# The middle stage of a hybrid attention layer as pairs of half-array matmuls

**Trace summary.** The page is one execution under the profiler, slowest core; times in us unless marked ns, Lnnn a source line. Parts: engine busy times, 40 slices in busy tenths (PEclk is TensorE's granted clock), DMA queues, the critical chain, the costliest instruction groups (busy, mean ns, idle before and its releaser), DMA issues.

```text
span 3942.7 us, 60713 instructions; the slowest of 8 cores (3920.0 to 3942.7 us)
## 1 busy us (share of the span) xinstructions
PE 3517.8 (89%) x19996; PEld 1622.2 (41%) x19996; DVE 1341.5 (34%) x2444; ACT 1999.1 (51%) x2581; POOL 710.2 (18%) x605
## 2 busy tenths in 40 slices
PE   1588788888669999999999999986499999999999
PEld 0233333333223333233333333322366677666765
DVE  1344344444313443434344343434121122111221
ACT  1155455564458888788887888850122222212221
POOL 3222211220001110101111010112022222222222
PEclk9899899999789999999999999998799999999999
DMA  9743526891140120101111010101610111111110
GB/s 144 101 76 69 96 42 89 126 142 60 35 158 32 34 70 22 60 33 44 45 37 70 17 60 28 44 33 65 229 54 33 49 54 54 36 51 49 54 53 23
DMA packets 153078, 253.43 MB, mean 64 GB/s; under 512 B 58960, under 2 KB 100560, under 8 KB 147920
## 3 DMA queue, kind: packets, MB, share of 16 engines
q1 hardware_dynamic: 84672, 203.41, 15.9%
q0 software_dynamic: 68112, 46.14, 10.2%
HBM read 217.00 MB, written 103.83 MB: 81 GB/s over the span
## 4 chain that ended last, share of the span: by engine, by line
PE 83%; DVE 5%; DMA 5%; issue 3%; ACT 2%; SPq 1%; POOL 1%; another core or an unknown queue 0%; DVEq 0%; POOLq 0%; ACTq 0%
PE PS L1094 37%; PE PS L1432 28%; PE PS L547 16%; DMA wm<-w_mod 1%; DMA wB<-w_in 1%; DVE ao L855 1%; DMA GF<-gf 1%; DMA AOA<-AOAd 1%; DVE ao L853 1%; PE PS L1141 0%; DVE bst L1236 0%; ACT LS L699 0%; ACT LS L698 0%; ACT RS L703 0%
## 5 line engine op out<-in xcount | busy, mean ns | idle before, releaser
L1176 ACT ACTIVATE P<-PS 128x1024 bf16<-128x1024 f32 x1152 | 1170.6, 1023 | 294.1 <-PE PS L1094 281.9
L1094 PE MATMUL PS<-P,VA 128*128 128x512 bf16 x2304 | 699.0, 385 | 12.0 <-DVE CO L1277 11.5
L1432 PE MATMUL PS<-h,W 128*128 128x256 bf16 x5120 | 567.4, 274 | 48.8 <-ACT rl L1482 29.6
L1432 PE MATMUL PS<-W,UT 128*128 128x512 bf16 x2560 | 555.8, 379 | 0.0
L1432 PEld LDWEIGHTS PS<-h,W 128*128 128x128 bf16 x5120 | 503.2, 98 | 113.9 <-issue 49.5
L691 ACT ACTIVATE PT<-PS 128x1024 bf16<-128x1024 f32 (+3 forms) x400 | 336.1, 843 | 410.8 <-PE PS L547 403.3
L1482 ACT ACTIVATE rl<-PS 128x512 f32<-128x512 f32 x320 | 190.8, 597 | 581.2 <-PE PS L1432 535.6
L1094 PE MATMUL PS<-QT,KTA 64*128 64x512 bf16 x2304 | 450.8, 388 | 11.7 <-DMA QT<-QTD 11.6
L1094 PE MATMUL PS<-h,wG 128*128 128x512 bf16 x1280 | 373.7, 384 | 16.2 <-DMA h<-HT 13.4
L1432 PEld LDWEIGHTS PS<-W,UT 128*128 128x128 bf16 x2560 | 250.5, 98 | 297.8
L1094 PEld LDWEIGHTS PS<-QT,KTA 64*128 64x128 bf16 x2304 | 110.5, 93 | 493.1 <-issue 489.8
(11 more groups left out here) (139 smaller groups left out, 3123.7 us busy)
## 6 DMA issues: line engine op xcount, KB each, us to landing
X<-x SPq DMA_DIRECT2D x40, 512.0 KB, 2.9
x<-X SPq DMA_DIRECT2D x20, 1024.0 KB, 7.0
xt<-xs SPq DMA_DIRECT2D x32, 512.0 KB, 4.0
xr<-xs SPq DMA_DIRECT2D x32, 512.0 KB, 4.2
ys<-x SPq DMA_DIRECT2D x32, 512.0 KB, 3.0
HT<-hT SPq DMA_DIRECT2D x10, 1024.0 KB, 7.2
h<-HT SPq DMA_DIRECT2D x10, 1024.0 KB, 5.9
HT<-hm SPq DMA_DIRECT2D x10, 1024.0 KB, 3.8
```

The costliest lines, as they stand in the source:

```text
L1094: return e.matmul(out, lhsT=l, rhs=r, start=first, stop=last, skip_group_check=True)
L1176: e.activation(out=P2[u % 3][:, :, :].rearrange("p h q -> p (h q)"), in_=PS[:, u % 2 * 1024:u % 2 * 1024 + 1024], func=AF.Exp, scale=0.125 ...
L1432: return e.matmul(out, lhsT=l, rhs=r, start=first, stop=last, skip_group_check=True)
```

**Old kernel.**

| quantity | value |
|---|---|
| median time of the kernel | 3956.43 us (3953.09 to 3959.76, 2 runs) |
| time of the profiled execution | 3944.2 us |
| its span on the slowest core | 3942.7 us |
| PE busy | 3517.8 us (89%) |
| PEld busy | 1622.2 us (41%) |
| ACT busy | 1999.1 us (51%) |
| DVE busy | 1341.5 us (34%) |
| POOL busy | 710.2 us (18%) |
| chain that ended last, PE at the middle stage's matmul line (L1094) | 37% of the span |
| granted TensorE clock, mean of each core | 0.954 to 0.961 |

**Computes.**

```python
def _block_attention(q, k, v):            # 8 query heads, 2 key heads of 64
    ...
        s = jnp.einsum('bqgrd,bkgd->bgrqk', qblk, k).astype(jnp.float32) * scale
        p = jax.nn.softmax(s, axis=-1).astype(v.dtype)
        return jnp.einsum('bgrqk,bkgd->bqgrd', p, v)
    ...

def _merge(a_o, b_o, ga, gb, w_br_a, w_br_b, w_out):
    m = jax.nn.sigmoid(ga) * (a_o @ w_br_a) + jax.nn.sigmoid(gb) * (b_o @ w_br_b)
    return m @ w_out

def _latent_layer(x, c, ctx_ak, ctx_av, ctx_bk, ctx_bv, lp):
    ...
    a_o = _block_attention(aq, jnp.concatenate([ctx_ak, ak], axis=1), jnp.concatenate([ctx_av, av], axis=1))
    b_o = _neighbourhood_attention(bq, bk, bv, ctx_bk, ctx_bv, nat_bias)
    x = x + g1 * _merge(a_o, b_o, ga, gb, w_br_a, w_br_b, w_out)
    h2 = _rmsnorm(x, n2) * (1 + sc2) + sh2
    return x + g2 * _mlp(h2, w1, w2)
```

**Patch.** A unit becomes one query head and two key tiles, so that the scores of one head fill both row halves of the array; the key halves of every second tile are exchanged in the first stage to make that possible. Each V matmul is split into two of 64 rows, which write two banks; VectorE adds the two banks once per head. The merge matmuls are split in the same way, and two outputs (both gates, both branches, both halves of O) are made at once: in the first half of a group each row half of the array serves one output, in the second half the other, with a wait between. All of these use four pairs of banks, handed out in turn; one tanh takes 1024 columns instead of 512. The buffers of exp results are four instead of three. A small simulation at build time, with fixed costs, sets the order of every engine. The Newton iteration for the inverse root keeps its eleven VectorE operations. The transposes T2 stay full-array, 16 to a piece.

```diff
--- before.py
+++ after.py
...
+ORDER2 = [8, 9, 0, 1, 2, 3, 4, 5, 6, 7]
+PIECES = {"G": 8, "B": 4, "O": 8, "T2": 1}
+N_UNIT = 8 * 8 * 18
+N_P2 = 4
...
+def merge_groups():
+
+    out = []
+    for n, m in enumerate(ORDER2):
+        prev = ORDER2[n - 1] if n else None
         for f in range(8):
-            group("GA", m, f)
-            group("BA", m, f)
+            out.append(("G", m, f))
             if f == 0 and prev is not None:
-                for s in range(4):
-                    group("O", prev, s, 0)
-                    if s:
-                        mark("X2", prev, s - 1)
-                    group("O", prev, s, 1)
-                    mark("X1", prev, s)
-            group("GB", m, f)
-            group("BB", m, f)
-            mark("MT", m, f)
-            if prev is not None and f == 0:
-                mark("X2", prev, 3)
-            if prev is not None and f in (2, 3, 4, 5):
-                group("T2", prev, f - 2)
-                if f == 5:
-                    mark("S2", prev)
-        mark("ME", m)
-    tail_from = starts[-1]
-    for s in range(4):
-        group("O", 7, s, 0)
-        if s:
-            mark("X2", 7, s - 1)
-        group("O", 7, s, 1)
-        mark("X1", 7, s)
-    mark("X2", 7, 3)
-    for q in range(4):
-        group("T2", 7, q)
-    mark("S2", 7)
-
-    n_units = 8 * 4 * 36
-    total = sum(c for _, c in quanta[:tail_from])
-    bonus = 2048
-    per = (total - 32 * bonus) / n_units
-    given, used, qi = 0.0, 0, 0
-    pend_v, fin, pieces = [], [], []
-    finished = set()
-
-    def open_(q):
-
-        x = quanta[q][0]
-        if x[0] == "f" and groups[x[1]][0] == "BA" and groups[x[1]][1] < 8:
-            return 4 * groups[x[1]][1] + 3 in finished
+                out += [("O", prev, s) for s in range(4)]
+            out.append(("B", m, f))
...
+    def make(self):
...
+        while n_v < N_UNIT or self.gi < len(self.groups):
+            self.run(self.now)
+            now = self.now
+            if n_s < N_UNIT and n_s - n_v < N_P2 and (n_s < 2 or self.done.get(("E", n_s - 2), 1e9) + 0.1 <= now):
+                got = self.take(now, ("S", n_s))
+                if got:
+                    pe.append(("S", n_s, got[0], got[1]))
+                    self.now = now + 0.222
+                    self.done[("S", n_s)] = self.now
+                    deps = [("S", n_s)] + ([("V", n_s - N_P2)] if n_s >= N_P2 else [])
+                    self.job("act", ("E", n_s, got[0]), 0.95, deps, 0, ("E", n_s), got[0])
+                    n_s += 1
+                    continue
+            if self.slots < self.PACE * n_v and self.piece_of_merge():
+                continue
+            if n_v < n_s and self.done.get(("E", n_v), 1e9) + self.LAT <= now:
+                prev = None
+                hd = n_v // 18
+                if n_v % 18 == 0 and (hd < 2 or self.done.get(("FC", hd - 2), 1e9) <= now):
+                    got = self.take(now, ("A", hd))
+                    if got:
+                        acc, prev = got
+                if acc is not None:
+                    pe.append(("V", n_v, acc, prev))
+                    self.now = now + 0.444
+                    self.done[("V", n_v)] = self.now
+                    if n_v % 18 == 17:
+                        deps = [("V", n_v)] + ([("FM", hd - 2)] if hd >= 2 else [])
+                        self.job("dve", ("FC", hd, acc), 1.4, deps, 0, ("FC", hd), acc)
+                        if hd + 4 < 64:
+                            self.sp(self.now, "QL", hd + 4)
+                        acc = None
+                    n_v += 1
+                    continue
+            if self.piece_of_merge():
+                continue
+            self.now += 0.03
...
+    PACE = 2.0
...
+        if self.piece == PIECES[kind] // 2 and kind != "T2" and self.half_at + 0.35 > now:
+            return False
+        self.steps["pe"].append(("f", self.gi, self.piece, self.fill, self.fill_was if self.piece == 0 else None))
+        now += 1.3 if kind == "T2" else 0.444
...
+        if kind == "G":
+            k = 8 * n + x
+            deps = [ev] + ([("EB", k - 2)] if k >= 2 else [])
+            self.job("act", ("GT", self.gi, self.fill), 0.98, deps, 0, ("GT", k), self.fill)
+        elif kind == "B":
+            k = 8 * n + x
+            deps = [ev, ("GT", k)] + ([("MT", ORDER2[(k - 1) // 8], (k - 1) % 8)] if k else [])
+            self.job("dve", ("EB", self.gi, self.fill), 1.25, deps, 0, ("EB", k), self.fill)
...
-        QT = [sbuf(s2, "QT%d" % k, [128, 4, 512], BF16) for k in range(2)]
-        P2 = [sbuf(s2, "P2_%d" % k, [128, 2, 512], BF16) for k in range(3)]
+        QT = [sbuf(s2, "QT%d" % k, [128, 512], BF16) for k in range(4)]
+        P2 = [sbuf(s2, "P2_%d" % k, [128, 2, 512], BF16) for k in range(N_P2)]
...
-        tg = [sbuf(s2, "tg%d" % k, [128, 512], F32) for k in range(2)]
-        m1 = sbuf(s2, "m1", [128, 512], F32)
-        m2 = [sbuf(s2, "m2_%d" % k, [128, 512], F32) for k in range(2)]
+        tg = [sbuf(s2, "tg%d" % k, [128, 1024], F32) for k in range(2)]
+        mm2 = sbuf(s2, "mm2", [128, 1024], F32)
...
+        def tiles_of(u):
+
+            t, j, kv, p = u // 144, u % 144 // 18 // 2, u // 18 % 2, u % 18
+            return t, j, kv, (2 * p + kv, 2 * p + 1 - kv)
...
+                if st[0] == "S":
+                    _, u, b, was = st
+                    t, j, kv, kts = tiles_of(u)
+                    hd = u // 18
+                    free2(was)
+                    if u % 18 == 0:
+                        e.wait_ge(qt_ld[hd % 4], 32 * (hd // 4 + 1))
+                    for x in range(2):
+                        rows = slice(64 * x, 64 * x + 64)
+                        ins = mm(bank(2 * b + x), KTA[rows, kts[x] * 128:(kts[x] + 1) * 128], QT[hd % 4][rows, :], True, True)
+                    ins.then_inc(score2, 1)
+                elif st[0] == "V":
+                    _, u, b, was = st
+                    t, j, kv, kts = tiles_of(u)
+                    free2(was)
+                    e.wait_ge(exp2, u + 1)
+                    for x in range(2):
+                        for half in range(2):
+                            rows = slice(64 * half, 64 * half + 64)
+                            ins = mm(bank(2 * b + half), VA[rows, kts[x], 64 * kv:64 * kv + 128], P2[u % N_P2][rows, x, :],
+                                     u % 18 == 0 and x == 0, u % 18 == 17 and x == 1)
...
-                elif st[0] == "S":
-                    u = st[1]
-                    t, j, kt = u // 144, u % 144 // 36, u % 36
-                    if u >= 2:
-                        e.wait_ge(exp2, u - 1)
-                    if u % 144 == 0:
-                        e.wait_ge(qt_ld[t % 2], 16 * (t // 2 + 1))
-                    for h in range(2):
-                        rows = slice(64 * h, 64 * h + 64)
-                        ins = mm(bank(2 * (u % 2) + h), KTA[rows, kt * 128:(kt + 1) * 128], QT[t % 2][rows, j, :], True, True)
-                    ins.then_inc(score2, 1)
-                elif st[0] == "V":
-                    u = st[1]
-                    kt = u % 36
-                    e.wait_ge(exp2, u + 1)
-                    if kt == 0 and u >= 36:
-                        e.wait_ge(acc_free, 2 * (u // 36))
-                    for h in range(2):
-                        ins = mm(bank(4 + h), VA[:, kt, 64 * h:64 * h + 128], P2[u % 3][:, h, :], kt == 0, kt == 35)
-                    ins.then_inc(value2, 1)
+                        continue
+                    depth = PIECES[kind]
+                    phase = piece // (depth // 2)
+                    if phase == 1 and piece == depth // 2:
+                        e.wait_ge(fill_half, halves)
+                    for x in range(2 * piece % depth, 2 * piece % depth + 2):
+                        for half in range(2):
+                            o = half if phase == 0 else 1 - half
+                            rows = slice(64 * half, 64 * half + 64)
+                            if kind == "G":
+                                l, r = wG[rows, x, o * 1024 + f * 128:o * 1024 + (f + 1) * 128], h2[n % 2][rows, x, :]
+                            elif kind == "B":
+                                l = wR[rows, 4 * o + x, f * 128:(f + 1) * 128]
+                                r = AOB[n % 2][rows, x, :] if o else aoa_of(m)[rows, x, :]
+                            else:
+                                l, r = MT[rows, x, f * 128:(f + 1) * 128], wO[rows, x, o * 512:(o + 1) * 512]
+                            ins = mm(bank(2 * b + o), l, r, phase == 0 and x == 0, phase == 1 and x == depth - 1)
+                    if piece == depth - 1:
+                        ins.then_inc(fill2, 1)
+                    elif piece == depth // 2 - 1:
+                        ins.then_inc(fill_half, 1)
+                        halves += 1
...
-                    if u >= 3:
-                        e.wait_ge(value2, u - 2)
```

(295 more changed lines are left out.)

203 lines of the change are left out of this document (79 added, 124 removed).

**Forecast.** TensorE was taken to bound the middle stage, with ScalarE last after the change: 1315 us plus 75 gives 1390, 133 under 1523; with 10 us elsewhere, 3956 - 143 = 3813 us, 8 in 10 between 3745 and 3890.

**Effect.** Faster: a run takes 5.4% less time than it did.

The kernel became faster: the ratio of its time to that of the kernel before is 0.946 (95% interval 0.944 to 0.948), so 3956.43 us become about 3742 us, 214 us less. Executions in which one die ran at a lower granted clock are left out of this ratio; the profiled execution took 3732.6 us.

What follows compares the result with a forecast made beforehand.

Steps and rivals of the forecast that it cites:

- TensorE bounds the middle stage, and 0.19 us of each unit of 1.29 us lie at two edges: Middle stage: five slots take 1.10 us, the rest is lost at half-array/full-array edges; 219 us over 1152 units.
- TensorE's new floor of 1267 us for the stretch: First to last score matmul: without edges, 1152 units of 1.10 us each, under the 1523 us before.
- ScalarE ends last, with a floor of 1315 us: Middle stage: 1152 exps at 1.075 us make 1238 us, 72 wide tanh about 77 more.
- 75 us on top of the floor for the order, waits and bank pairs: Middle stage: static order, waits between merge-group halves and bank pairs held during evictions add 75 us, giving 1390 us.
- 10 us for the tail and the other stages: Merge tail, already free of edges, and the other stages stay nearly as they are; 10 us of gain allowed.
- The other side: Middle stage: each pair costs 0.32 us, a unit 1.60 instead of 1.29, kernel 4313 us; slower given 0.06.

**Why the prediction was right about the cause and short on the size.**

The main cause of the outcome is what was forecast: the edges between half-array and full-array matmuls are gone, 2302 before and 32 now in TensorE's list up to the last score. With value and merge matmuls put back to full-array, and all else left as changed, 2192 edges came back, and the stretch from the first to the last score matmul went from 1327 to 1506 us: 179 of the 196 us that the change had saved there. The forecast was 3813 us in a range from 3745 to 3890; about 3742 us came. The direction was right, the gain of 143 us was too small by a third, and the time fell just below the range. Of the 71 us that were missing, 48 are a floor for ScalarE that was set too high (1315 us, where TensorE's own was 1267), 15 an allowance for waits, and 8 the tail of the stage.

**TensorE bounds the middle stage, and 0.19 us of each unit of 1.29 us lie at two edges: right.** A unit, the scores of one exp with two value and two merge matmuls (or as many pairs of halves), now takes 1.08 us. Over 1152 units the forecast had 219 us at the edges; the runs showed 0.081 to 0.088 us for an edge, or 179 us. The first figure is what an undisturbed unit loses. Over the whole stretch an edge gave back less; for one part that is because waits for ScalarE came in its place (with a shorter exp on both sides the same edges were worth 191 us), and the rest stays open.

The Trainium skill (TensorEngine Tiling (Array Packing), Key Properties) says that a change of the tiling mode, not one of the tile alone, drains TensorE. The traces agree: in the kernel before the two merge matmuls ahead of a score start at 2002.23 us and stream for 0.44, and the load for the score comes at 2002.76. Such loads come after 0.42 or 0.23 us without one; the load path of this stage has 2382 gaps in the kernel before, 2278 with value and merge matmuls full-array again, and 604 in the changed kernel.

**TensorE's new floor of 1267 us for the stretch: right.** It was 1152 units of five slots of 0.22 us, a slot being the time of one full matmul or one pair of halves; 0.216 came. The stretch has 5710 pairs of half matmuls, which make 1233 us, and 256 transposes, busy for 17: 1250 us.

**ScalarE ends last, with a floor of 1315 us: wrong, the step that failed.** Two exps merged in one line of the timeline of the kernel before, 2.15 us from 2000.89, had been read as 1.075 us for each. One exp takes 1.02 us, as the mean of 1023 ns of the group of exps, in the same rows, also said. The second exp of that line stands alone in a view that begins later:

```profile
2002.02 1.02 ACT L1176 ACTIVATE P<-PS 128x1024 bf16<-128x1024 f32 x1
```

It started 0.11 us after the first had ended, and 0.55 us after its score matmuls at 2001.47, the same distance as for the exps around it (2003.31 after 2002.76): TensorE, the slower engine, set the pace, and the line held a wait as well. With 1.023 us for each of 1152 exps and 72 tanh the floor comes to 1252 us, below TensorE's 1267. In the changed kernel, where ScalarE sits idle before exps for 135 us in place of 294, the timeline shows six in a row, and the group of exps in the stretch shows what one takes alone:

```profile
1999.98 5.93 ACT L1346 ACTIVATE P<-PS 128x1024 bf16<-128x1024 f32 x6
```

```profile
L1346 ACT ACTIVATE P<-PS 128x1024 bf16<-128x1024 f32 x1151 | 1129.6, 1030 | 135.4 <-PE PS L1238 107.2 <-issue 2.3
```

That is 0.98 us from one start to the next, (5.93 - 1.03) / 5, and 1151 exps and 73 tanh make ScalarE busy for 1189 us in 1327, below TensorE's floor, not above it. With a quarter taken off the width of the exps ScalarE had 223 us less work and the stretch became 21 us shorter, 1306 us: TensorE ends last. With TensorE's floor of 1267 in place of 1315 the same sum gives 1342 us for the stretch, 15 from what was measured.

**75 us on top of the floor for the order, waits and bank pairs: nearly right.** It was 60 us over 1267, or 77 over the 1250 us counted in the trace. Some 21 are waits for ScalarE, 10.6 a wait for the first queries; the rest wasn't traced.

**10 us for the tail and the other stages: too small.** From the last score to the first down projection of the last stage the kernel needs 208 us in place of 226 (medians of the eight cores), and with value and merge matmuls full-array again 208 as well. So these 18 us belong to the rest of the change (two outputs in a group, wider tanh and evictions) and not to the half-array form. Which of these it is was not tried.

**The other side, weights of a row half that can't be loaded while that half streams, 1.60 us a unit: it didn't come.** In the changed kernel the weights of the next scores are loaded on both halves while the value pair ahead streams over the same rows, and a slot stays at 0.216 us. The 0.32 us a pair that this side was priced with, the distance from scores to values before, was itself one slot and an edge. The Trainium skill (TensorE: Matmul & The Clock Gate, Part 3: Packing small matmuls) has the rule that a weight load overlaps matmuls in flight only when the row group differs, and beside it that the background weight buffer lets a load be pulled ahead. By the first alone each pair would have waited for its weights, for which the prediction's estimate was 4313 us; the trace agrees with the second.

**What to carry to other kernels.**

Where half-array and full-array matmuls alternate, count the changes between them and put 0.08 to 0.09 us on each: here 2192 of them were 4.5% of the kernel, and splitting the full ones into two halves on two banks cost nothing in streaming. Put the matmuls of one kind together (that was not tried here), or make all of one kind. Making only some of them so leaves most of the edges: with the value matmuls alone full-array there were 2016 edges and 160 us were lost again, with the merge matmuls alone 1716 edges and 148 us. And price an engine's back-to-back work from the mean of one instruction, or from a place where it is never short of data: a merged line of the timeline on an engine that isn't the bottleneck also holds the other engine's pace.

**What the runs showed of the hardware.**

- A pair of 64-row matmuls of 512 columns takes 0.216 us, also with two weight loads in each slot. One full-array matmul takes as long: in the last stage of the kernel before 128 of them in a row last 27.79 us.

```profile
3016.21 27.79 PE L1432 MATMUL PS<-W,UT 128*128 128x512 bf16 x128
```

- Exps of 1024 columns have a duration of 1.02 to 1.03 us alone, but in a row they followed one another every 0.98 us (six in 5.93 us), so neighbours overlap by some 0.05 us.
- The cost goes by the edges and not by the matmuls: with the value matmuls full-array again the stretch was 160 us longer (1984 more edges), with the merge matmuls 148 (1684), and with both only 179 (2192).
